# Two-layer decoder on eight cores: the first products grouped by k, one halo column less, and a warm-up on non-zero values

## The edit

- K, V and the first two Q blocks (now 0 to 3) are computed together: block p holds their tiles for k = 2p and 2p + 1, and the four outputs grow in four PSUM banks at once. The transfers of x and these blocks alternate; the parameters move from ScalarE's queue into SyncE's, ahead of x.
- Squares of x are taken and added by pairs as x comes; the mean's matrix is set in memory on the chip and is used behind block 3. The statistics, scores and transposes move one block or two later, and V is transposed into bank 7.
- Layer 0 behind Q takes a halo of 15 columns: 147 instead of 148 (149 for two of three conv parts, 162 for the pool's matmuls). Q keeps 148.
- The warm-up is 40 matmuls, not 36, on a tile with eight different values that VectorE writes, not on zeros written by GpSimd.

```diff
-NCV = N0 + 2
-N_TIME = N0 + PM
-N_PAST = HALO + OWN
+PRE = HALO - 1
+C_PRE = C_OWN - PRE
+N_L0 = PRE + OWN + T_S
+NCV = N_L0 + 2
+N_TIME = N_L0 + PM
+N_PAST = PRE + OWN
 K_HALO = HALO + W
 K_NEW = T_S + W
 KSM = K_HALO + K_NEW
-WARM_UPS = 36
+WARM_UPS = 40
+BUSY = 1.71, -0.347, 0.859, -1.403, 0.551, 1.187, -0.713, -1.629
...
-    in_cols = [16, 17] + [12 + t for t in range(4)]
+    for p in range(B_FIRST):
+        tiles += [("in", 2 * p + i, n) for n in (16, 17, 12, 13) for i in range(2)]
+    in_cols = [14, 15]
...
-            return acc[:, 2 + i, 0:2 * N0].rearrange("p (a n) -> p a n", a=2)
+            return acc[:, 2 + 2 * i:4 + 2 * i, 0:N0]
...
-                sp.dma_start(raw_block(b), stream[0, :, b * BW:(b + 1) * BW]).then_inc(first_in[b], 16)
+                sp.dma_start(raw_block(b), stream[b // CB, :, b % CB * BW:(b % CB + 1) * BW]).then_inc(first_in[b], 16)
 
             for i in range(4):
                 if i < 2:
                     cols = slice(BW // 2 * i, BW // 2 * (i + 1))
                     sp.dma_start(raw_block(0)[:, cols], stream[0, :, cols]).then_inc(half_in[i], 16)
+                if i == 0:
+                    sp.dma_start(prm[:, 0:G_ALL], ins["params"]).then_inc(params_in, 16)
                 sp.dma_start(xT[:, 2 * i:2 * i + 2, :], ins["x_cols"][:, 2 * i:2 * i + 2, :]).then_inc(x_in[i], 16)
-            for b in range(1, CB):
-                first_block(b)
-            for c in range(1, CHUNKS):
-                if c == 2:
+                if i:
+                    first_block(i)
+            for c in range(B_FIRST // CB, CHUNKS):
+                if c == B_FIRST // CB:
                     sp.dma_start(const[:, :], ins["const"]).then_inc(const_in, 16)
...
-            nc.gpsimd.memset(zeros[:, :], 0.0).then_inc(zeros_ready, 1)
+            nc.gpsimd.memset(mean_w[:, :], 1.0 / D).then_inc(mean_w_ready, 1)
...
+            def first_products(b):
+                for i in range(BT):
+                    if b == 0 and i == BT // 2:
+                        pe.wait_ge(half_in[1], 16)
+                    out, k = i // 2, 2 * b + i % 2
+                    if out == 0:
+                        pe.wait_ge((scaled_even, scaled_odd)[k % 2], b + 1)
+                    x = slice(0, NX) if out < 2 else slice(C_HALO, C_FAR)
+                    product(b, i, out, 0, acts[:, k, x], k == 0, k == KC - 1)
+
             def in_block(b):
-                if b < B_Q:
-                    bank, c0, x = b, 0, slice(0, NX)
-                elif b < B_CONV:
-                    bank, c0, x = 2 + (b - B_Q) // 2, (b - B_Q) % 2 * N0, slice(C_HALO, C_FAR)
+                if b < B_CONV:
+                    bank, c0, x = b, 0, slice(C_HALO, C_FAR)
                 else:
                     c, part = divmod(b - B_CONV, 3)
                     bank, c0 = CONV_BANKS[c], part * NCV
-                    x = slice(C_HALO - 2 if part < 2 else C_HALO, C_FAR)
+                    x = slice(C_PRE - 2 if part < 2 else C_PRE, C_FAR)
...
-                    ins_ = nc.tensor.transpose(acc[0:n, 5, P * j:P * (j + 1)], vT[:, c:c + n], ident)
+                    ins_ = nc.tensor.transpose(acc[0:n, 7, P * j:P * (j + 1)], vT[:, c:c + n], ident)
...
-                    product(b, i, d, 0, mix[:, k, :], b < B_OUT2 and k == 4, b >= B_OUT2 and k == 3)
+                    product(b, i, d, 0, mix[:, k, 0:N_L0], b < B_OUT2 and k == 4, b >= B_OUT2 and k == 3)
...
-                pe.wait_ge(zeros_ready, 1)
+                pe.wait_ge(busy_ready, 1)
                 for _ in range(WARM_UPS):
-                    nc.tensor.matmul(acc[:, 7, 0:2 * W], zeros[:, 0:P], zeros[:, :], start=True, stop=True)
+                    nc.tensor.matmul(acc[:, 7, 0:2 * W], busy[:, 0:P], busy[:, :], start=True, stop=True)
 
             warm_up()
             for b in range(BLOCKS):
 
                 wait_raw(b)
-                if b < B_OUT:
+                if b < B_FIRST:
+                    first_products(b)
...
-                    up_block(b, B_UP0, PAIR_UP0, 1, C_HALO, N0)
+                    up_block(b, B_UP0, PAIR_UP0, 1, C_PRE, N_L0)
                 elif b < B_P0:
                     d, q = divmod(b - B_DN0, 4)
-                    down_block(b, d, q, PAIR_DN0 + d // 2, N0, 0)
+                    down_block(b, d, q, PAIR_DN0 + d // 2, N_L0, 0)
...
-                if b == 2:
+                if b == 3:
+                    pe.wait_ge(mean_w_ready, 1)
+                    mean(0, 7, NX)
+                if b == 5:
                     pe.wait_ge(const_in, 16)
-                    mean(0, 7, NX)
-                if b == 3:
                     k_stats()
-                if b == 4:
                     turn_v()
+                if b == 6:
                     q_stats(0)
-                if b == 6:
+                if b == 7:
                     q_stats(1)
-                if b == 7:
+                if b == 8:
                     scores()
-                if b == 8:
+                if b == 9:
                     scores_small()
-                if b == 11:
+                if b == 12:
                     turn_probs(0)
-                if b == 12:
+                if b == 13:
                     turn_probs(1)
                     turn_probs_small()
-                if b == 13:
+                if b == 14:
                     values()
-                if b == 14:
+                if b == 15:
...
-            act.dma_start(prm[:, 0:G_ALL], ins["params"]).then_inc(params_in, 16)
             nc.scalar.preload_act_table_set("natural_log_exp_and_others")
 
             act.wait_ge(params_in, 16)
             for k in range(0, KC, 2):
                 act.wait_ge(x_in[k // 2], 16)
                 scale_x(0, k, 0, NX, G_MIX0).then_inc(scaled_even, 1)
-            nc.scalar.activation(sq_x[:, 0:4, :], xT[:, 0:4, :], ACT.Square).then_inc(squared, 1)
+                nc.scalar.activation(sq_x[:, k:k + 2, :], xT[:, k:k + 2, :], ACT.Square).then_inc(squared, 1)
...
-                dve.wait_ge(block_done, 2)
+                dve.wait_ge(block_done, B_FIRST)
...
+            for j, value in enumerate(BUSY):
+                ins_ = nc.vector.memset(busy[:, :].rearrange("p (n j) -> p n j", j=len(BUSY))[:, :, j], value)
+            ins_.then_inc(busy_ready, 1)
             nc.vector.memset(eps, EPS).then_inc(eps_ready, 1)
             nc.vector.memset(rs_time[:, N_PAST:N_PAST + PM], 1.0)
             nc.vector.memset(soft[:, 2, :, :], 0.0)
             nc.vector.memset(q_new[:, :, :], 0.0)
             dve.wait_ge(params_in, 16)
             nc.vector.tensor_scalar(q_gain, gain(G_Q), DH ** -0.5, None, ALU.mult)
-            for k in range(1, KC, 2):
-                dve.wait_ge(x_in[k // 2], 16)
+            def add_x_pair(p):
+
+                dve.wait_ge(squared, p + 1)
+                then(nc.vector.tensor_tensor(sq_x[:, 2 * p, :], sq_x[:, 2 * p, :], sq_x[:, 2 * p + 1, :], ALU.add))
+                if p:
+                    ins_ = nc.vector.tensor_tensor(sums[:, 0, :], sums[:, 0, :] if p > 1 else sq_x[:, 0, :], sq_x[:, 2 * p, :],
+                                                   ALU.add)
+                    if p < KC // 2 - 1:
+                        then(ins_)
+                    else:
+                        ins_.then_inc(sums_ready[0], 1)
+
+            for p in range(KC // 2):
+                k = 2 * p + 1
+                dve.wait_ge(x_in[p], 16)
                 nc.vector.tensor_scalar(acts[:, k, :], xT[:, k, :], gain(G_MIX0 + k), None, ALU.mult).then_inc(scaled_odd, 1)
-            then(nc.vector.tensor_tensor(sq_x[:, 4:8, :], xT[:, 4:8, :], xT[:, 4:8, :], ALU.mult))
-            dve.wait_ge(squared, 1)
-            then(sum_x(4))
-            then(sum_x(2))
-            nc.vector.tensor_tensor(sums[:, 0, :], sq_x[:, 0, :], sq_x[:, 1, :], ALU.add).then_inc(sums_ready[0], 1)
+                if p:
+                    add_x_pair(p - 1)
+            add_x_pair(KC // 2 - 1)
```

More of the change, by code:

```diff
@@ L68 @@
 RAW_SLOTS = 12
+B_FIRST = 4
 FIRST_FF = 6, 8
@@ L81 @@
 G_ALL = 54
-C_ID, C_MEAN, C_HEAD, C_COLS = 0, P, 2 * P, 3 * P
+C_ID, C_HEAD, C_COLS = 0, P, 2 * P
 def up_tile(b, first):
@@ L152, in trunk_program @@
         hid = place("hidden", [P, NFF, N0])
-        where[0] = hid_at + 4 * NFF * 2 * N0
+        where[0] = hid_at + 4 * NFF * 2 * N_L0
         const = place("const", [P, C_COLS])
@@ L159, in trunk_program @@
         nsinks = place("nsinks", [P, N_HEADS + 2])
-        t_sb = place("t_sb", [P, 2, N0])
-        s_sb = place("s_sb", [P, 2, 2, N0])
+        t_sb = place("t_sb", [P, 2, N_L0])
+        s_sb = place("s_sb", [P, 2, 2, N_L0])
         sums = place("sums", [P, 2, NX])
@@ L168, in trunk_program @@
         pool_old = place("pool_old", [P, KC, PM])
-        zeros = place("zeros", [P, 2 * W], BF16)
+        mean_w = place("mean_w", [P, P])
+        busy = place("busy", [P, 2 * W], BF16)
         tail = place("tail", [P, KC, PM + T_S])
@@ L185, in scratch @@
             left[0] = (at + n + 31) // 32 * 32
```

(80 more changed lines are left out.)

25 lines of the change are left out of this document (10 added, 15 removed).

## The program it belongs to

```python
def trunk(x, ...):
    for layer in range(2):
        h = rmsnorm(x, norm_mix[layer])
        if layer == 0:
            xa, gc, gb, q, k, v = jnp.split(h @ w_in, SPLITS, axis=-1)
            ya, cbuf = short_conv(xa, gc, gb, conv_st, conv_w)      # 3 taps over time, gated
            q, k = rmsnorm(q, q_norm), rmsnorm(k, k_norm)           # per head, 64
            yb = swa(q, k, v, ...)                                  # window of 128, sinks, 8 heads, 2 KV heads
            x = x + jnp.concatenate([ya, yb], axis=-1) @ w_out
        else:
            yc, pbuf = pool_mix(h, ...)                             # means of the last 2, 4, 8, 16 rows; 15 rows back
            x = x + yc
        x = x + jnp.square(jax.nn.relu(rmsnorm(x, norm_mlp[layer]) @ w_up[layer])) @ w_down[layer]   # 4096 wide
    return x, ...                                                   # and the new states of conv, K, V and pool
```

## The kernel as it stood

| | us |
|---|---|
| median of 3 runs | 334.26 (333.8 to 334.37) |
| profiled execution, its own time | 334.33 |
| its span, slowest core (core 5) | 332.5 |
| spans of all cores | 329.4 to 332.5 |
| TensorE busy with matmuls | 325.0 (98%) |
| TensorE's share of the chain that ended last | 96% |
| mean memory traffic | 255 GB/s |

### One profiled run, no edit

How to read it: one execution, slowest core, us unless ns; L and a number is a source line. 1 busy time by engine, 2 the same in 40 slices (tenths; PEclk the granted TensorE clock), 3 DMA queues, 4 the chain that set the end, 5 groups by cost and what they waited for, 6 DMA issues and landing times.

```text
span 332.5 us, 5895 instructions; the slowest of 8 cores (329.4 to 332.5 us)
## 1 busy us (share of the span) xinstructions
PE 325.0 (98%) x2628; PEld 317.2 (95%) x2628; DVE 71.6 (22%) x201; ACT 53.1 (16%) x154; POOL 5.6 (2%) x15
## 2 busy tenths in 40 slices
PE   6899999999999999999999999999999999999995
PEld 5689897999999999999999999999999999999995
DVE  0611794301011111100111111662112110000100
ACT  1324253002011111111111111512111110000000
POOL 0000300100000000000000000000000000000000
PEclk9799999999999999999999999999999999999999
DMA  6999999999999999997777778689999999800000
GB/s 136 374 317 331 339 260 348 338 166 167 342 339 349 315 341 335 344 310 266 265 268 264 258 257 278 224 274 301 269 305 301 273 287 309 295 19 16 2 16 18
DMA packets 14633, 84.94 MB, mean 255 GB/s; under 512 B 2208, under 2 KB 3632, under 8 KB 4752
## 3 DMA queue, kind: packets, MB, share of 16 engines
q1 hardware_dynamic: 14192, 84.14, 79.2%
q0 software_dynamic: 272, 0.39, 0.4%
q10 hardware_dynamic: 144, 0.03, 0.1%
HBM read 83.79 MB, written 0.93 MB: 255 GB/s over the span
## 4 chain that ended last, share of the span: by engine, by line
PE 96%; DMA 2%; DVE 0%; ACT 0%; issue 0%; SPq 0%; DVEq 0%; ACTq 0%
PE acc L361 93%; DMA residual<-in_x_cols 2%; PE acc L436 1%; PE acc L476 1%; PE acc L462 1%; PE acc L489 0%; PE acc L423 0%; PE acc L379 0%; PE acc L454 0%; PE acc L407 0%; ACT acts L639 0%; PE acc L414 0%; PE acc L469 0%; SPq L304 0%; DVE t_sb L1017 0%
## 5 line engine op out<-in xcount | busy, mean ns | idle before, releaser
L361 PEld LDWEIGHTS acc<-acts,w_raw 128*128 128x128 f32 x1312 | 162.7, 191 | 7.5 <-issue 4.8
L361 PE MATMUL acc<-acts,w_raw 128*128 128x148 f32 (+3 forms) x1312 | 166.9, 289 | 3.0 <-ACT acts L639 2.9
L361 PE MATMUL acc<-hidden,w_raw 128*128 128x148 f32 (+1 forms) x1024 | 122.4, 282 | 0.0
L361 PEld LDWEIGHTS acc<-hidden,w_raw 128*128 128x128 f32 x1024 | 122.2, 190 | 0.0
L1010 DVE TENSOR_SCALAR s_sb<-acc 128x296 f32<-128x296 f32 (+1 forms) x32 | 14.1, 448 | 89.1 <-PE acc L361 85.1
L813 ACT ACTIVATE hidden<-s_sb 128x296 f32<-128x296 f32 (+1 forms) x32 | 13.7, 436 | 97.4 <-DVE s_sb L1010 97.4
L1017 DVE TENSOR_TENSOR t_sb<-acc,rs 128x148 f32<-128x148 f32 (+1 forms) x16 | 4.9, 304 | 104.4 <-PE acc L361 104.4
L361 PE MATMUL acc<-mix,w_raw 128*128 128x148 f32 x128 | 16.3, 289 | 0.0
L361 PEld LDWEIGHTS acc<-mix,w_raw 128*128 128x128 f32 x128 | 16.2, 190 | 0.0
L639 ACT ACTIVATE acts<-residual,params 128x148 f32<-128x148 f32 (+2 forms) x20 | 7.8, 428 | 35.0 <-DVE residual L983 20.4
L753 ACT ACTIVATE pool_h<-residual,params 128x4 f32<-128x4 f32 x8 | 2.4, 296 | 49.4 <-DVE residual L1019 49.4
(11 more groups left out here) (124 smaller groups left out, 100.5 us busy)
## 6 DMA issues: line engine op xcount, KB each, us to landing
w_raw<-in_stream SPq DMA_DIRECT2D x77, 1024.0 KB, 8.7
residual<-in_x_cols SPq DMA_DIRECT2D x4, 276.0 KB, 8.1
out_y_cols<-residual SPq DMA_DIRECT2D x4, 132.0 KB, 2.2
w_raw<-in_stream SPq DMA_DIRECT2D x2, 256.0 KB, 7.8
w_raw<-in_stream SPq DMA_DIRECT2D x1, 512.0 KB, 7.1
masks<-in_masks SPq DMA_DIRECT2D x1, 266.0 KB, 19.6
const<-in_const SPq DMA_DIRECT2D x1, 192.0 KB, 8.6
out_pool_new<-tail POOLq DMA_DIRECT2D x1, 76.0 KB, 5.4
```

What stands on the lines that cost most here:

```text
L361: ins_ = nc.tensor.matmul(acc[:, bank, c0:c0 + n], w, x, start=first, stop=last)
```

## Measured

New time over old: 0.9913, so faster.

| | before | after |
|---|---|---|
| median, us | 334.26 | 330.85 (330.31 to 331.65, 5 runs) |
| ratio, 95% interval | | 0.9913 (0.9896 to 0.9929) |
| span of the slowest core, profiled execution | 332.5 (core 5) | 329.1 (core 0) |
| spans of all cores | 329.4 to 332.5 | 326.8 to 329.1 |

The kernel became faster by 3.4 us by the medians, 2.9 us (2.4 to 3.5) by the ratio.

The account below looks back on a forecast made before the run. TensorE was taken to set the end behind the opening. From 334.3 us, 1.1 us for the column and 2.3 us for the opening gave 330.9; 0.4 us for a clock fall made it 331.3 us, range 330.1 to 333.1.

Parts of the forecast that it names:

- The column: Layer 0 behind Q and the pool matmuls: 1376 instructions lose one column of 0.81 ns each, 1.1 us, all on the path.
- The opening: K, V, first two Q blocks and the mean: 11.8 us at full clock instead of 14.15 us, 2.3 us less.
- What the old opening lost: Opening before: products come as x does, one per k, and the clock falls to 0.50 after TensorE stood idle.
- The idle time ahead of the first product: Between warm-up and first product: four more warm-ups shorten it by some 0.5 us; x still arrives at about 9.8 us.
- The 0.4 us left for a fall of the clock: Opening on the slowest core: allowance for a shorter fall of the clock, taking 330.9 us to 331.3 us.
- No new wait: Behind the opening: statistics and attention keep nearly their distance in blocks, so no new wait was seen.
- The reading of the mean clock: Core 5 before: mean clock 0.994, so 0.006 of 332.5 us is 2.0 us; all lost again gives 332.9 us.
- The way to slower: Opening: weight blocks delay x, TensorE idles, half the products at lower clock; adds 5.7 + 2 us, 338.6 us; slower 0.04.

## Review

### Why the time came out as predicted, and which steps did not hold

The time, 330.85 us, lies near the 331.3 us predicted. The main cause is in two parts of nearly the same size, the new order of the first products and their transfers, which shortens the opening, and the column less in the halo; a third part of the change, the values in the warm-up, is the condition for both. Mean times of executions at full clock: 333.91 us before (11 executions), 332.28 us with all of the change but the narrower halo (6), 330.88 us with all of it (5, in another comparison). The opening is thus worth 1.6 us and the column 1.4 us. The new warm-up alone gave 333.68 us, 0.2 us and within the noise. The mean span over all cores of these executions says the same: 330.9 us before and with the new warm-up alone, 329.4 us with all but the narrower halo, 328.2 us with all. With the old warm-up put back, the cores that kept their clock had 329.2 us at the old halo and 327.8 us at the new one. So the opening's part belongs to the new order of the products and transfers, and at full clock the warm-up adds nothing; how much comes from the products and how much from the transfers was not taken apart.

- **The column.** Predicted: 1376 instructions of 0.81 ns, 1.1 us. Measured 1.3 us by the ratios and 1.4 us by the means, and a pace of 124.5 against 125.3 ns in the stretch from 110 to 170 us. This step held.
- **The opening.** Predicted: the first four blocks and the mean take 11.8 instead of 14.15 us, 2.3 us less. Measured 1.6 us by the means of the times. Both ends were off. The 14.15 us were read from core 5, the slowest of one execution; over the eight cores of that execution the stretch took 13.7 us. In the kernel after it took 12.4 us up to the start of the next block: 11.9 us, close to the prediction, on the four cores that ran through it, but up to 13.3 us on three others that waited for weights.
- **What the old opening lost.** Predicted: time lost to x that comes late and to a clock that falls. On core 5 it had fallen to 0.50, the lower level, behind 2.93 us of idle time, and 1.7 us of clock were lost. Not every execution has this: 7 of 11 executions of the kernel before had a core with a mean clock of 0.995 or less; they took 334.24 us on average, the other four 333.33 us. By this comparison the fall cost 0.9 us where it came, and 0.6 us on average. In the profiled execution no other core fell, and four of the eight waited 0.61 to 1.81 us for V's weights instead, a wait that the prediction did not count.
- **The idle time ahead of the first product.** Predicted: shorter by some 0.5 us, with x at about 9.8 us as before. In fact it vanished: on the slowest core x came at 6.6 us, the warm-up started 0.95 us later, behind eight small writes of VectorE (1.07 us), and lasted until the first product at 8.23 us. Over the eight cores the first product starts no earlier than before to speak of (8.4 against 8.5 us). The 0.4 us left for a fall of the clock were not needed: no core of 11 executions with the new order and the 40 matmuls on values had a mean clock under 0.997.
- **No new wait.** Missed: the slowest core waited 0.83 us at 21.57 us for the weights of the fifth block, as TensorE now reaches them earlier, and two other cores waited 0.62 and 0.56 us within the first four. It gives back a part of the gain.
- **The reading of the mean clock.** 0.994 over 332.5 us was read as 2.0 us lost in the opening, where the windows show 1.7. A part of the mean lies behind the last matmul, where it costs nothing: core 5 of the kernel after has a mean of 0.998 and these two windows, without a matmul, at its end (us, busy us of the engines with their instructions, clock, DMA share, GB/s).

```profile
325.00:326.00 1.00, 0.00 (x0) 0.00 (x0) 0.00 (x0) 0.00 (x0) 0.00 (x0) 0.79 0.46 135
326.00:327.00 1.00, 0.00 (x0) 0.00 (x0) 0.00 (x0) 0.00 (x0) 0.00 (x0) 0.50 0.00 0
```

- **The way to slower.** Named: x delayed by weight blocks, TensorE idle between pairs, half of the opening at the lower clock, 338.6 us. The last pair of x did come later (14.80 against 11.84 us), but TensorE had work until then. The true danger was not seen. With the 40 warm-up matmuls on zeros, and nothing else in the program changed, the kernel takes 357.64 us (the kernel before on the same chip 334.34 us): two or four cores run at a clock of 0.81 from about 12 to 173 us. The prediction counted the warm-up by its length alone; with zeros in it the new order lost its clock in 21 of 22 executions on two chips, with 40 matmuls on values in none of 11.

That the sum fits so well is partly luck. The opening gave 0.7 us less than its term, the column 0.2 to 0.3 us more, and the 0.4 us for a fall were not needed, so that the errors nearly cancel. And that the clock stays up hangs on the values in the warm-up, to which the prediction gave no part.

The Trainium skill, "TensorE: Matmul & The Clock Gate", Part 1, tells of a peak-current limiter that takes a die to 13/16 of the clock when three of its cores run dense matmuls, holds it while the load lasts, and is not tripped by operands that are all zero. The level agrees with this case (0.81). The extent does not: pairs of cores fell, cores 2 and 3 alone in 7 executions with the other two cores of their die at full clock, and the clock came back at about 173 us under the same load, while with 40 matmuls on values none of the eight cores fell in 11 executions; so here the measurement decides. Zeros in the warm-up did not help; they went ahead of nearly all the falls.

That the jump from zeros to data is what trips it is argued, not shown: no run here measures current. In its favour: the old order, whose products start with waits between them, took 359 us or more in 3 of 27 executions behind zeros, the new order 356 us or more in 21 of 22.

### What to carry to other kernels

Size a term on the spread of cores and executions, not on the one slowest core of one profile: what that core lost is the bad case, and the next one is close behind. To tell small parts apart, compare the mean span of all cores as well as the time of the slowest: here it separated 1.5 us, 1.3 us and nothing where the times left some tenths in doubt. When a change makes TensorE start densely on all cores at once, look at the granted clock of each core in several executions, and treat the warm-up's values, not only its length, as a part of the kernel. The mean clock of a core has its idle end in it; read a fall from windows.

### What the runs showed of the hardware

- The granted clock has a third value here, 0.81, between its two levels of 1.2 and 2.4 GHz, that lasted some 160 us and ended with TensorE busy (0.81 until 170 us, 1.00 from 175 us). Where the cores are on record they fell in pairs (0 and 1 never, 2 and 3, 4 and 5, 6 and 7), one to three pairs at once; with the new order a fallen core took 353 to 358 us, the others 326 to 332 us.
- The values of the warm-up decided on it: with the program and its timing equal, a fall in 8 of 8 executions with 40 matmuls on zeros, in 0 of 5 with 40 on eight values, though not beside each other on one chip. On the chip of the 8 it was 2 of 6 with 28 on values; on another chip 13 of 14 with 36 on zeros, 0 of 6 with 40 on values. Whether the number of matmuls matters beside the values is open.
- Zeros bring TensorE to its full pace as well as values do. The 40 matmuls took 5.9 to 7.2 us on zeros and 5.8 to 7.3 us on values over the eight cores; between 3 and 4 us 7 matmuls ran on every core with either, later 11 or 12 in a us. On zeros the first products ran at 1.00 until about 12 us. The granted clock's rows show 1.00 for the whole warm-up, the slower part too, so there the pace has to be read from the instructions.
- An odd width of 147 columns from an odd start cost nothing: the pace fell by 0.8 ns, the share of one column.
